# First two weight tiles of a stage split in the stage before it, in a matmul kernel with three-pass products

### Which function is being tuned?

```python
for l in range(DEPTH):                       # first model
    h = modulate(rms_norm(x, norm_mix[l]), sh1, sc1)
    k, v, q, u, f, gt = jnp.split(h @ w_in[l], IN_SPLITS, axis=-1)
    ...
    x = x + g1 * merge_branches(o, u, f, gt, pool_w[l], ..., w_out[l])
    hf = modulate(rms_norm(x, norm_ffn[l]), sh2, sc2)
    x = x + g2 * conv_ffn(hf, w_up[l], conv_w[l], w_down[l])
...
for l in range(DEPTH):                       # second model
    xn = rms_norm_2(x, norm1_g[l])
    x = x + mixing_sublayer(xn, w_in[l], ...)
    xn = rms_norm_2(x, norm2_g[l])
    x = x + peer_ffn(xn, peer_wq[l], peer_keys[l], peer_u[l], peer_v[l])
```

### What does the change do?

The ring's four slots, and the two slots of `split`, go on in turn from one stage into the next (`follow`). Ahead of every weighted stage but the first, in the stage before it (for merge: in pooling and Fourier), ScalarE writes the high halves and VectorE the low halves of its first two tiles (`high_ahead`, `low_ahead`); in modulation and choose GpSimd writes the low halves, and in mixing it writes those of the first tile. The next stage starts with these tiles given. Merge and feed-forward up also split the first two chunks of the right-hand operand of the residual stage behind them, and choose now loads and splits the first two tiles of experts, ahead of scatter. Calls of `hold_clock` at the start of stages go from 4 to 1 (residual), 2 to 1 (`lead_pe`), 1 to 0 (natural) and 7 to 1 (experts).

```diff
     def fetch(self, sp, i, s):
-        sp.dma_start(self.ring[:, s, 0:self.width], tile(self.dram, self.base + i * RAW + s)).then_inc(self.loaded[s], 16)
-
-    def begin(self, sp, before=None):
-
-        for s in range(RAW):
+        sp.dma_start(self.ring[:, self.slot(s), 0:self.width], tile(self.dram, self.base + i * RAW + s)).then_inc(self.loaded[s], 16)
+
+    def begin(self, sp, before=None, count=RAW):
+
+        for s in range(self.begun, count):
             if before:
-                last = (before.n - 1 - s) // RAW
-                sp.wait_ge(before.low_ready, (last * RAW + s + 1) * 2)
+                sp.wait_ge(before.low_ready, (before.n - RAW + s + 1) * 2)
             self.fetch(sp, 0, s)
-        self.begun = True
-
-    def load(self, sp, ahead=None, rows=None):
+        self.begun = count
...
+    def slot(self, s):
+
+        return (s + self.shift) % RAW
+
+    def half_slot(self, s):
+        return (s + self.shift) % SPLIT
+
+    def follow(self, before):
+
+        self.shift = (before.shift + before.n) % RAW
+
+    def split_ahead(self, ahead_high, ahead_low):
+
+        self.ahead, self.ahead_high, self.ahead_low = True, ahead_high, ahead_low
+
+    def high_ahead(self, act, s, free=None):
+        act.wait_ge(self.loaded[s], 16)
+        for half, cols in enumerate(self.halves):
+            if free:
+                free(act, half)
+            self.nc.scalar.activation(self.split[:, self.half_slot(s), 0, cols], self.ring[:, self.slot(s), cols], ACT.Copy).then_inc(self.ahead_high, 1)
+
+    def low_ahead(self, eng, s, nth, ops=None):
+        for half, cols in enumerate(self.halves):
+            eng.wait_ge(self.ahead_high, 2 * nth + half + 1)
+            (ops or self.nc.vector).tensor_tensor(
+                self.split[:, self.half_slot(s), 1, cols], self.ring[:, self.slot(s), cols], self.split[:, self.half_slot(s), 0, cols].bitcast(F32),
+                ALU.subtract).then_inc(self.ahead_low, 1)
+
+    def high_given(self, act):
+        if self.ahead:
+            act.sem_inc(self.high_ready, 2 * SPLIT)
+
+    def low_given(self, dve):
+        if self.ahead:
+            dve.sem_inc(self.low_ready, 2 * SPLIT)
+
+    def given(self, i, s):
+
+        return self.ahead and isinstance(i, int) and i == 0 and s < SPLIT
+
+    def left(self, t):
+
+        return lambda eng, half: eng.wait_ge(self.halves_used, (t + SPLIT) * 2 + half + 1)
 
     def high(self, act, i, s):
+        if self.given(i, s):
+            return
         act.wait_ge(self.loaded[s], i * 16 + 16)
         for half, cols in enumerate(self.halves):
             act.wait_ge(self.halves_used, (i * RAW + s) * 2 + half + 1)
-            self.nc.scalar.activation(self.split[:, s % SPLIT, 0, cols], self.ring[:, s, cols],
+            self.nc.scalar.activation(self.split[:, self.half_slot(s), 0, cols], self.ring[:, self.slot(s), cols],
                                       ACT.Copy).then_inc(self.high_ready, 1)
 
     def low(self, eng, i, s, ops=None):
 
+        if self.given(i, s):
...
     def lead_high(self, act, half):
 
+        if self.ahead:
+            return
         cols = self.halves[half]
         for s in range(SPLIT):
             act.wait_ge(self.loaded[s], 16)
             act.wait_ge(self.halves_used, 2 * SPLIT)
...
     def lead_act(self, act, weights):
 
 
+        weights.high_given(act)
         self.take_root(None, act)
         weights.lead_high(act, 0)
         for c in range(DC):
@@ -540,6 +593,7 @@
 
     def lead_dve(self, dve, weights):
 
+        weights.low_given(dve)
         self.take_root(dve)
         weights.lead_low(dve, 0)
...
-        hold_clock(self.k, 7, 2)
+        hold_clock(self.k, 7, 1)
...
+            weights.high_given(act)
+            if weights.ahead:
+                act.sem_inc(chunk_high, SPLIT)
+            turns(act, chunks, split, first=weights.ahead)
+            ahead.high_ahead(act, 0, weights.left(chunks - 2))
+            norm.warm(act)
+            for n in range(DC):
+                act.wait_ge(added, (n + 1) * streams)
+                norm.square(act, n)
+                if also:
+                    also.square(act, n)
+            ahead.high_ahead(act, 1, lambda eng, half: eng.wait_ge(summed, (half + 1) * HALF))
...
+                if not weights.given(i, s):
+                    weights.low(dve, i, s)
+                    dve.wait_ge(chunk_high, i * RAW + s + 1)
+                    nc.vector.tensor_tensor(k.chunk[:, s % SPLIT, 1, 0:tokens], one(src, i * RAW + s)[:, 0:tokens],
+                                            k.chunk[:, s % SPLIT, 0, 0:tokens].bitcast(F32), ALU.subtract).then_inc(chunk_low, 1)
                 if rows:
                     rows.add(dve, i * RAW + s)
 
-            turns(dve, chunks, split, unrolled=rows is not None)
+            weights.low_given(dve)
+            if weights.ahead:
+                dve.sem_inc(chunk_low, SPLIT)
+            turns(dve, chunks, split, unrolled=rows is not None, first=weights.ahead)
+            ahead.low_ahead(dve, 0, 0)
...
+            ahead.low_ahead(dve, 1, 1)
...
-            hold_clock(k, 7, 4)
+            hold_clock(k, 7, 1)
...
+            for s in range(SPLIT):
+                ahead.high_ahead(act, s, weights.left(tiles - SPLIT + s))
+
+        @block.gpsimd
+        def _(pool):
+            for s in range(SPLIT):
+                ahead.low_ahead(pool, s, s, nc.gpsimd)
+            pool.wait_ge(ahead_low, 2 * SPLIT)
...
+                if j >= n - SPLIT:
+                    ahead.high_ahead(act, j - n + SPLIT, weights.left(j))
...
-            hold_clock(k, 6, 1)
...
+            for s in range(SPLIT):
+                ahead.low_ahead(dve, s, s)
...
         def _(act):
+            for s in range(SPLIT):
+                ahead.high_ahead(act, s)
             for u in range(n):
...
+            ahead.high_ahead(act, 0, weights.left(n_tiles - 2))
+            act.wait_ge(merged, SPLIT * 2 + 1)
+            for c in range(SPLIT):
+                nc.scalar.activation(k.chunk[:, c, 0, t], k.yT[:, c, t], ACT.Copy).then_inc(chunk_high, 1)
+            ahead.high_ahead(act, 1, weights.left(n_tiles - 1))
...
+                if isinstance(n, int) and n == DC - 1:
+                    ahead.low_ahead(dve, 0, 0)
+                    for c in range(SPLIT):
+                        dve.wait_ge(chunk_high, c + 1)
+                        nc.vector.tensor_tensor(k.chunk[:, c, 1, t], k.yT[:, c, t], k.chunk[:, c, 0, t].bitcast(F32),
+                                                ALU.subtract).then_inc(chunk_low, 1)
...
-            weights.load(sp)
+            weights.load(sp, ahead, count=SPLIT)
...
+                if s >= RAW - SPLIT:
+                    ahead.high_ahead(act, s % SPLIT, weights.left(last_turn * RAW + s))
...
-            hold_clock(k, 7, 7)
+            hold_clock(k, 7, 1)
...
+            weights.low_given(dve)
             for s in range(SPLIT):
-                prepare_early(0, s)
+                split_early(0, s)
```

More of the change, by code:

```diff
@@ L162, in one, with turns @@
     return ap[:, bass.ds(n, 1), :].rearrange("p a m -> p (a m)")
-def turns(eng, n, body, unrolled=False, skip=0):
+def turns(eng, n, body, unrolled=False, skip=0, first=False):
     if unrolled:
@@ L171, in turns @@
         return
-    if skip:
+    apart = first or skip > 0
+    if apart:
         for s in range(skip, RAW):
             body(0, s)
-    with eng.Fori(int(skip > 0), n // RAW) as i:
+    with eng.Fori(int(apart), n // RAW) as i:
         for s in range(RAW):
@@ L179, in turns, with turns_ahead @@
         body(n // RAW, s)
-def turns_ahead(eng, n, prepare, finish, first=False, unrolled=False, lead=None):
+def turns_ahead(eng, n, prepare, finish, first=False, unrolled=False, lead=None, given=False):
     full, rest = (n - SPLIT) // RAW, (n - SPLIT) % RAW
@@ L196, in turns_ahead @@
         lead()
-    else:
+    elif not given:
         for s in range(SPLIT):
@@ L264, in refill @@
             self.fetch(sp, i, s)
-        if not self.begun:
-            self.begin(sp)
+        self.begin(sp)
         if rows:
@@ L302, in lead_high @@
             act.wait_ge(self.halves_used, 2 * SPLIT)
-            self.nc.scalar.activation(self.split[:, s, 0, cols], self.ring[:, s, cols], ACT.Copy).then_inc(self.high_ready, 1)
+            self.nc.scalar.activation(self.split[:, self.half_slot(s), 0, cols], self.ring[:, self.slot(s), cols], ACT.Copy).then_inc(self.high_ready, 1)
     def lead_low(self, dve, half):
+        if self.ahead:
+            return
         cols = self.halves[half]
@@ L319, in part @@
     def part(self, s, first, width):
-        return lambda p: self.split[:, s % SPLIT, p, first:first + width]
+        return lambda p: self.split[:, self.half_slot(s), p, first:first + width]
     def ready(self, pe, i, s, half):
@@ L595, in _, with residual_stage @@
             norm.spread_root(pe)
-def residual_stage(k, tokens, weights, chunks, src, gate, xT, ahead=None, norm=None, rows=None, also=None):
```

(56 more changed lines are left out.)

67 lines of the change are left out of this document (37 added, 30 removed).

### Where does the old version spend its time?

The page is one execution under the profiler, slowest core; times in us unless marked ns, Lnnn a source line. Parts: engine busy times, 40 slices in busy tenths (PEclk is TensorE's granted clock), DMA queues, the critical chain, the costliest instruction groups (busy, mean ns, idle before and its releaser), DMA issues. The chain is left out here.

```text
span 3504.6 us, 65061 instructions
## 1 busy us (share of the span) xinstructions
PE 3354.6 (96%) x20528; PEld 2904.9 (83%) x20528; DVE 2441.5 (70%) x4853; ACT 1766.0 (50%) x3349; POOL 522.1 (15%) x428
## 2 busy tenths in 40 slices
PE   7999999999989998999899999999999889999999
PEld 6757777778769998889778999998789778999998
DVE  5557776767566775569776777766659777777776
ACT  4443243333356655646654444544656664445444
POOL 0000000000000001548620000000648630000000
PEclk8989999999999998999999999999999999999999
DMA  5115444435125554335035555555335135555554
GB/s 189 55 55 180 150 144 131 145 109 177 63 62 178 160 179 151 114 121 173 19 131 187 186 186 186 186 189 178 120 109 168 48 101 186 186 186 188 187 187 156
DMA packets 139222, 508.81 MB, mean 145 GB/s; under 512 B 15968, under 2 KB 16352, under 8 KB 138208
## 3 DMA queue, kind: packets, MB, share of 16 engines
q1 hardware_dynamic: 138384, 504.56, 44.2%
q10 hardware_dynamic: 720, 2.71, 0.2%
HBM read 506.16 MB, written 1.05 MB: 145 GB/s over the span
## 5 line engine op out<-in xcount | busy, mean ns | idle before, releaser
L286 ACT ACTIVATE split<-ring 128x512 fp32r<-128x512 f32 (+1 forms) x1700 | 1061.8, 628 | 1400.8 <-PE ps L217 1332.6
L293 DVE TENSOR_TENSOR split<-ring,split 128x512 fp32r<-128x512 f32 (+1 forms) x1404 | 956.9, 686 | 643.1 <-ACT split L286 622.5
L217 PE MATMUL ps<-h2T,split 128*128 128x256 f32 x7776 | 984.7, 284 | 6.7 <-DVE gates L2006 4.7
L217 PEld LDWEIGHTS ps<-h2T,split 128*128 128x128 f32 x7776 | 967.3, 192 | 28.7 <-DVE gates L2006 5.1
L217 PE MATMUL ps<-split,chunk 128*128 128x512 f32 x3072 | 735.3, 391 | 4.6 <-DVE chunk L2535 2.6
L293 POOL TENSOR_TENSOR split<-ring,split 128x512 fp32r<-128x512 f32 x296 | 388.8, 1328 | 2253.4 <-ACT split L286 2247.4
L217 PEld LDWEIGHTS ps<-split,chunk 128*128 128x128 f32 x3072 | 563.9, 188 | 115.8 <-DVE chunk L2535 3.8
L217 PE MATMUL ps<-hT,split 128*128 128x512 f32 (+1 forms) x3504 | 635.6, 341 | 9.5 <-DVE split L293 5.8
L217 PEld LDWEIGHTS ps<-hT,split 128*128 128x128 f32 x3504 | 536.9, 188 | 106.1 <-DVE hT L529 13.0
L2391 PE MATMUL ps<-ring 128*128 128x128 f32 x1024 | 147.4, 289 | 44.2 <-POOL ring L2379 27.7
L217 PE MATMUL ps<-act_chunk,split 128*128 128x512 f32 (+1 forms) x1056 | 186.1, 337 | 0.0
(11 more groups left out here) (349 smaller groups left out, 3156.3 us busy)
## 6 DMA issues: line engine op xcount, KB each, us to landing
ring<-peer_uv SPq DMA_DIRECT2D x456, 512.0 KB, 3.5
ring<-w_up SPq DMA_DIRECT2D x88, 512.0 KB, 3.6
ring<-w_choose SPq DMA_DIRECT2D x88, 512.0 KB, 3.5
ring<-w_mixing SPq DMA_DIRECT2D x68, 512.0 KB, 3.5
ring<-w_merge SPq DMA_DIRECT2D x64, 512.0 KB, 4.3
ring<-w_down SPq DMA_DIRECT2D x44, 512.0 KB, 3.6
mix_row_ring<-w_mod SPq DMA_DIRECT2D x40, 512.0 KB, 3.6
ffn_row_ring<-w_mod SPq DMA_DIRECT2D x40, 512.0 KB, 4.1
```

The costliest lines, as they stand in the source:

```text
L217: ins = nc.tensor.matmul(out, lhsT(a), rhs(b), start=first and n == 0, stop=last and n == len(PASSES) - 1)
L286: self.nc.scalar.activation(self.split[:, s % SPLIT, 0, cols], self.ring[:, s, cols], ACT.Copy).then_inc(self.high_ready, 1)
L293: (ops or self.nc.vector).tensor_tensor(self.split[:, s % SPLIT, 1, cols], self.ring[:, s, cols], self.split[:, s % SPLIT, 0, cols].bitcas ...
```

### How long did it take before?

| quantity | value |
|---|---|
| median of three runs | 3497.53 us (3495.62 to 3498.39) |
| profiled execution, its own time | 3506.59 us |
| span of the profile | 3504.6 us |
| TensorE busy | 3354.6 us (96%) |
| VectorE busy | 2441.5 us (70%) |
| ScalarE busy | 1766.0 us (50%) |
| GpSimd busy | 522.1 us (15%) |
| mean granted TensorE clock | 0.975 |
| matmuls of `hold_clock` (L225) | 164 matmuls, 67.6 us busy |

### What happened to the run time?

About level: a run takes 0.25% less time than it did.

The changed kernel took 3488.82 us in the median of 20 runs (3476.71 to 3504.89), the kernel before 3499.03 us in the median of 20 runs made beside them. The ratio is 0.9975 with a 95% interval from 0.9963 to 0.9987, so 8.7 us or 0.25% less; the medians themselves lie 10.2 us apart.

A forecast was written before the change was run, and what follows sets the result against it. TensorE, busy 96% of the span, was taken to bound the kernel. Savings of 9.4 + 4 + 10 + 2.4 = 25.8 us, trimmed to 24 for tails and clock, gave 3474 us, range 3462 to 3488.

The forecast's parts named there:

- the term for the clock: Stage borders: growing tails or TensorE starting at a lower clock with less filler take 1.8 us off the sum.
- the half-clock case: Eighteen borders: splits add some 2.6 us each, first products run at half clock; about 3508 us; chance of slower 0.03.
- Experts: Start of experts: with two tiles given, one filler call and the chunk's split remain, 4.7 us saved twice, 9.4 us.
- Merge: Merge's first product: most of its 2.96 us wait for a split tile goes, 2 us twice, 4 us.
- Residual starts: Four residual starts: three filler calls fewer save 2.1 us, longer stage before takes 1.29; about 0.6 us each, 2.4 us.
- Natural: Start of natural: the filler call saved is given back by the longer stage before, so 0.
- Leads: Eight norm-led stages: without VectorE's weight splits mid-chain and one filler call, first products come 1.2 us earlier each, about 10 us.

### Why was the prediction right in direction and wrong in size?

The prediction was 3474 us, 24 us less than before, and said "a little less" for a lower clock. Measured were 8.7 us less. That it came out faster at all rests on the two starts of experts; the other sixteen borders cost as much clock as they saved, or more.

The main cause is the granted clock. It fell from 0.9792 (35 runs of the kernel before) to 0.9741 (20 runs of the changed one): 35 us more of each run at half clock, 180 instead of 145. At the same clock, 0.975, the spans are 3485.9 against 3506.8 us, so the change gains 21 us; as the kernels ran, the mean spans are 3488.4 and 3496.1. The lower clock took back some 13 of the 21 us. These are lines through runs of two sessions, so the split is good to a few us.

The step that failed is the term for the clock. The prediction took 1.8 us off its sum for "the tail of a stage grows or TensorE starts at a lower clock with less filler", and named the half-clock case only as the unlikely way to end slower, at 0.03. What the clock took is some 13 us. The prediction treated the calls of `hold_clock` as pure cost, 0.7 us each. Cutting the same calls in the kernel before, with nothing split ahead, lowered the clock to 0.9728 and made that kernel slower, ratio 1.0034 (1.0015 to 1.0053), though it did 7 us less at equal clock. Some 13 us of the half clock in that kernel's trace stand behind the two starts of experts, where the changed kernel has no gap; but three of its four residual starts fell to half clock as well, as they did with the residual calls cut alone. Putting the calls of residual, leads and natural back into the changed kernel brought the clock from 0.9741 to 0.9767.

A second part of the clock loss comes from the tails, which the prediction had counted for their length alone. VectorE's low halves of the second tile stand behind its last addition, and TensorE's idle time before the residual start went from 1.52 to 2.73 us in the first merge, from 1.63 to 3.19 at the next one. With all fillers but those of experts put back the clock was still 0.0025 under that of before. The fillers of these two starts, behind 2.73 and 3.19 us of idle time, then took 4.51 us instead of 2.82, so most of them ran at half clock; those of the other two, behind 1.48 and 2.12 us, took 2.82. In the kernel before, with 0.6 to 1.6 us of idle time and the same fillers, none of the four starts fell. That is one trace each, and the idle time was not changed by itself, so this part is likely and not shown.

The sum itself, 25.8 us, was some 5 us too high at the same clock. The two starts of experts brought what they should, the other sixteen borders 8 to 12 us instead of 16.4. Term by term:

- Experts, 4.7 us twice: right. The distance from filler to first product went from 5.97 to 0.84 us and from 6.11 to 0.85, and the kernel with only these two tiles ahead was as fast as the whole change: 0.9976 against 0.9975, 9.2 us less at the same clock, with no loss in clock (0.9801).
- Merge, 2 us twice: too high. Its waits went from 2.96 to 1.60 us and from 2.87 to 1.76; they now end with VectorE's first step in the stage and no longer with a split tile.
- Residual starts, 0.6 us four times, 2.4 us: right in sum. From the last fillers of the stage ahead to the first product it was 1.0, 0.7, 1.0 and 0.0 us shorter, 2.8 us in all. But three of four starts then ran partly at half clock, with 17, 16 and 33 matmuls in five us instead of 22, 23 and 41.
- Natural, 0: close, it starts 0.4 us later in both layers.
- Leads (the eight stages that begin with a norm), 1.2 us each: too high for the first product. Counted from the first matmul that spreads the norm's root, it came 4.2 us later before and after in three of the eight, 0.2 to 0.3 us earlier in four (3.00 to 2.71 us in mixing, both at half clock), and 0.6 us earlier in one, the first choose (3.01 to 2.41), where 0.3 of it is a higher clock. More was won further on, since VectorE no longer splits in the middle of the chain: the first 48 products of the first q and k ended 16.8 us behind that matmul instead of 18.0, at the same clock. At the first feed-forward up the clock over the norm and its first products was 0.82 instead of 0.91; there the 48 products ended 0.5 us earlier, but the sums ahead of them took 5.58 us instead of 4.58.

Together the sixteen borders other than experts gained 8 us at the same clock and lost more than that to it: the kernel with all of the change but its part for experts is slower than before, ratio 1.0022 (1.0004 to 1.0039), at a clock of 0.9734.

The Trainium skill, page "TensorE: Matmul & The Clock Gate", section "HAM oscillation — how this bites in real kernels", tells of a kernel in which waits between bursts of matmuls throttle the clock, so that each burst behind a wait starts at half rate. This case's traces agree: the first residual products of the changed kernel took 0.34 us each behind 2.73 us of idle time and one filler call, and 0.25 before the change, behind 1.52 us and four. By that section half of the throttled time is lost; the slopes of all kernels here, 2.3 to 3.2 us for 0.001 of clock (7 us at half clock), make it 0.33 to 0.45.

### What carries over to other kernels?

Matmuls that nobody reads may be holding the clock for those behind them: price a filler by the time it takes and by the clock in the stretch after it, and take it out only where no idle time is left around it, as at experts. Work moved into the tail of a stage lengthens the idle time there, which may cost clock even where the next stage's first product comes earlier. Of a change spread over many borders, take first the border with the long wait: here two of eighteen gave the whole gain, and the rest nothing that could be measured.

### What did the runs show of the hardware that was not expected?

The mean granted clock of one and the same kernel varies from run to run, 0.970 to 0.979 in 20 runs of the changed kernel, and its span follows it, 3503 us at 0.970 and 3475 at 0.979. Nearly all the scatter of a kernel's time is the clock: the runs of the changed kernel lie 1.4 us about the line. A profiled pair can differ by 20 us more than the medians for that reason alone.
